# Attention weights normalized while TensorE turns them, by diagonal matrices that GpSimd builds

### What does this kernel compute?

```python
# NSA, two branches (selected blocks, window) and a compressed one, each with its own gate
o = sum(gate_b * softmax(q @ k_b.T + mask_b) @ v_b for b in branches)

# SWA: 16 meta keys, the previous and the own block of 128, a sink in the denominator
def sink_softmax(s, mask, sink):
    s = jnp.where(mask, s.astype(jnp.float32), NEG_INF_2)
    m = jnp.maximum(jnp.max(s, axis=-1, keepdims=True), sink)
    p = jnp.exp(s - m)
    return p / (jnp.sum(p, axis=-1, keepdims=True) + jnp.exp(sink - m))
```

### What was edited?

Before, VectorE multiplied the weights of a pair with the factors (NSA: reciprocal times gate; SWA: reciprocal), in two operations. Now it only forms the factors. GpSimd multiplies the identity with the four factors of a pair (two units, two query tiles) into four diagonal matrices, 128 x 512 in one operation. TensorE turns the weights by a matrix product with such a diagonal in place of the transpose by the identity. VectorE copies the odd unit of each pair out of PSUM (in SWA only in the last four rounds), ScalarE the even one.

```diff
+            for p in range(PAIRS):
+                pool.wait_ge(n_p, p + 1)
+                if p >= 2:
+                    pool.wait_ge(n_pt, 2 * p - 2)
+                pool.tensor_tensor(nD[p % 2], ident[:].unsqueeze(1).to_broadcast([P, 4, P]),
+                                   factors(p).unsqueeze(2).to_broadcast([P, 4, P]), ALU.mult).then_inc(diag_ok, 1)
...
             def turned(n):
-                pe.wait_ge(n_p, n // 2 + 1)
+                pe.wait_ge(diag_ok, n // 2 + 1)
...
-                for at_, src in ((0, 0), (P, P), (2 * P, 2 * P)):
-                    ins = nc.tensor.transpose(dst[:, at_:at_ + P], nP[:, n % 4, src:src + P], ident[:])
+                for at_, qt in ((0, 0), (P, 1), (2 * P, 1)):
+                    ins = nc.tensor.matmul(dst[:, at_:at_ + P], nP[:, n % 4, at_:at_ + P], nD[n // 2 % 2][:, 2 * (n % 2) + qt, :],
+                                           start=True, stop=True)
...
-                for n in (2 * p, 2 * p + 1):
-                    act.wait_ge(n_pt, n + 1)
-                    if n >= 4:
-                        act.wait_ge(n_o, n - 3)
-                    src = (acc[3], stat)[n % 2]
-                    nc.scalar.activation(nPT[:, n % 4, :], src[:, 0:384], ACT.Copy).then_inc(n_ptc, 1)
-                    if n < 8:
-                        nc.scalar.activation(npct[:, n // 4, n // 2 % 2, P * (n % 2):P * (n % 2) + P], src[:, 3 * P:4 * P], ACT.Copy).then_inc(n_cpt, 1)
+                act.wait_ge(n_pt, 2 * p + 1)
+                if p >= 2:
+                    act.wait_ge(n_o, 2 * p - 3)
+                nc.scalar.activation(nPT[:, 2 * p % 4, :], acc[3][:, 0:384], ACT.Copy).then_inc(n_ptc, 1)
+                if p < 4:
+                    nc.scalar.activation(npct[:, p // 2, p % 2, 0:P], acc[3][:, 3 * P:4 * P], ACT.Copy).then_inc(n_cpt, 1)
...
                 if p >= 2:
-                    dve.wait_ge(n_p, p - 1)
+                    dve.wait_ge(diag_ok, p - 1)
                 step(nc.vector.reciprocal(rec, nstat[:, 48 + 2 * first:52 + 2 * first]))
-                step(nc.vector.tensor_tensor(rec2, rec2, ngate[:, :, head:head + 5:4].rearrange("p q h -> p h q"), ALU.mult))
-                for qt in range(2):
-                    s = slice(P * qt, P * qt + P * (qt + 1))
-                    v = nP[:, first:first + 2, s]
-                    ins = nc.vector.tensor_tensor(v, v, rec2[:, :, qt:qt + 1].to_broadcast([P, 2, P * (qt + 1)]), ALU.mult)
-                ins.then_inc(n_p, 1)
+                nc.vector.tensor_tensor(rec2, rec2, ngate[:, :, head:head + 5:4].rearrange("p q h -> p h q"), ALU.mult).then_inc(n_p, 1)
+
+            def turned_out(p):
+                n = 2 * p + 1
+                dve.wait_ge(n_pt, n + 1)
+                if n >= 4:
+                    dve.wait_ge(n_o, n - 3)
+                ins = nc.vector.tensor_copy(nPT[:, n % 4, :], stat[:, 0:384])
+                if n < 8:
+                    ins = nc.vector.tensor_copy(npct[:, n // 4, p % 2, P:2 * P], stat[:, 3 * P:4 * P])
+                ins.then_inc(odd_copied, 1)
...
             for p in range(1, PAIRS):
                 normal(p)
+                turned_out(p - 1)
                 if p + 2 < PAIRS:
                     least(p + 2)
...
# SWA
+        def swa_pool_late(pool, step):
+            for p in range(KD):
+                pool.wait_ge(s_p, p + 1)
+                if p >= 2:
+                    pool.wait_ge(s_pm, p - 1)
+                pool.tensor_tensor(nD[p % 2], ident[:].unsqueeze(1).to_broadcast([P, 4, P]),
+                                   shares(p).unsqueeze(2).to_broadcast([P, 4, P]), ALU.mult).then_inc(diag_ok, 1)
...
-                    for d, s in ((0, META), (P, 144 + META), (2 * P, 144 + META + P)):
-                        ins = nc.tensor.transpose(acc[2 + h][:, d:d + P], sP[:, n % 4, s:s + P], ident[:])
+                    for d, s, qt in ((0, META, 0), (P, 144 + META, 1), (2 * P, 144 + META + P, 1)):
+                        ins = nc.tensor.matmul(acc[2 + h][:, d:d + P], sP[:, n % 4, s:s + P], nD[p % 2][:, 2 * h + qt, :], start=True, stop=True)
...
-                        v = sP[:, (2 * p + h) % 4, 144 * qt:144 * qt + META]
-                        if h == 0:
-                            ins = nc.tensor.transpose(stat[0:META, P * qt:P * qt + P], v, ident[:])
-                        else:
-                            ins = nc.tensor.matmul(stat[32:32 + META, P * qt:P * qt + P], v, ident[:], start=True, stop=True)
+                        ins = nc.tensor.matmul(stat[32 * h:32 * h + META, P * qt:P * qt + P], sP[:, (2 * p + h) % 4, 144 * qt:144 * qt + META],
+                                               nD[p % 2][:, 2 * h + qt, :], start=True, stop=True)
...
-                step(nc.vector.reciprocal(tot, tot))
-                for qt, (c, e, q) in enumerate(SQ):
-                    v = sP[:, 2 * p % 4:2 * p % 4 + 2, c:c + e]
-                    ins = nc.vector.tensor_tensor(v, v, tot.rearrange("p (h q) -> p h q", h=2)[:, :, qt:qt + 1].to_broadcast([P, 2, e]), ALU.mult)
-                ins.then_inc(s_p, 1)
+                nc.vector.reciprocal(tot, tot).then_inc(s_p, 1)
...
                 if p >= 2:
                     attn_lo(dve, p - 2, 3)
+                if p + 4 >= KD:
+                    turned_out(p)
                 dve.wait_ge(s_pm, p + 1)
```

More of the change, by code:

```diff
@@ L545, in build @@
         n_oc = sem("n_oc")
+        nD = [b[:].rearrange("p k t -> p (k t)")[:, 0:512].rearrange("p (n c) -> p n c", n=4) for b in (tu, th)]
+        diag_ok, odd_copied = sem("diag_ok"), sem("odd_copied")
         npc = scr[:, 0:1024].rearrange("p (h b n) -> p h b n", h=2, b=4)
@@ L633, in nsa_pool_late, with factors, copied @@
             pool.memset(npc, 0.0).then_inc(n_late, 1)
+            for p in range(PAIRS):
[4 more added lines that the diff above has]
+                                   factors(p).unsqueeze(2).to_broadcast([P, 4, P]), ALU.mult).then_inc(diag_ok, 1)
+        def factors(p):
+            return nstat[:, 56 + 4 * (p % 2):60 + 4 * (p % 2)]
+        def copied(n):
+            return (n_ptc, odd_copied)[n % 2], n // 2 + 1
         hidden = (acc[3], stat)
@@ L771, in turned @@
             def turned(n):
-                pe.wait_ge(n_p, n // 2 + 1)
+                pe.wait_ge(diag_ok, n // 2 + 1)
                 if n >= 2:
-                    pe.wait_ge(n_ptc, n - 1)
+                    pe.wait_ge(*copied(n - 2))
                 elif n == 1:
                     pe.wait_ge(n_vc, 4)
-                if 2 <= n < 10:
-                    pe.wait_ge(n_cpt, n - 1)
+                if n in (2, 4, 6, 8):
+                    pe.wait_ge(n_cpt, n // 2)
                 dst = (acc[3], stat)[n % 2]
-                for at_, src in ((0, 0), (P, P), (2 * P, 2 * P)):
-                    ins = nc.tensor.transpose(dst[:, at_:at_ + P], nP[:, n % 4, src:src + P], ident[:])
+                for at_, qt in ((0, 0), (P, 1), (2 * P, 1)):
+                    ins = nc.tensor.matmul(dst[:, at_:at_ + P], nP[:, n % 4, at_:at_ + P], nD[n // 2 % 2][:, 2 * (n % 2) + qt, :],
+                                           start=True, stop=True)
                 if n < 8:
@@ L801, in values @@
                         if part == 0:
-                            pe.wait_ge(n_ptc, n + 1)
+                            pe.wait_ge(*copied(n))
                             nc.tensor.matmul(dst[:, 0:SEQ], nvt[:, b, DH * g:DH * g + DH], nPT[:, n % 4, 0:SEQ], start=(b == 0 and j < 2), stop=False)
@@ L817, in nsa_pe @@
                 if p == 4:
-                    pe.wait_ge(n_cpt, 8)
+                    pe.wait_ge(n_cpt, 4)
+                    pe.wait_ge(odd_copied, 4)
                     for j in range(2):
@@ L1092, in normal @@
                 dve.wait_ge(n_exp, 4 * p + 4)
-                rec = nstat[:, 56 + 2 * first:60 + 2 * first]
+                rec = factors(p)
                 rec2 = rec.rearrange("p (h q) -> p h q", h=2)
                 if p >= 2:
-                    dve.wait_ge(n_p, p - 1)
+                    dve.wait_ge(diag_ok, p - 1)
                 step(nc.vector.reciprocal(rec, nstat[:, 48 + 2 * first:52 + 2 * first]))
-                step(nc.vector.tensor_tensor(rec2, rec2, ngate[:, :, head:head + 5:4].rearrange("p q h -> p h q"), ALU.mult))
-                for qt in range(2):
-                    s = slice(P * qt, P * qt + P * (qt + 1))
-                    v = nP[:, first:first + 2, s]
-                    ins = nc.vector.tensor_tensor(v, v, rec2[:, :, qt:qt + 1].to_broadcast([P, 2, P * (qt + 1)]), ALU.mult)
-                ins.then_inc(n_p, 1)
+                nc.vector.tensor_tensor(rec2, rec2, ngate[:, :, head:head + 5:4].rearrange("p q h -> p h q"), ALU.mult).then_inc(n_p, 1)
[8 more added lines that the diff above has]
+                ins.then_inc(odd_copied, 1)
             dve.wait_ge(n_mask, 4)
@@ L1124, in nsa_dve @@
                     attn_lo(dve, (p - 3) // 2)
+            turned_out(PAIRS - 1)
             attn_lo(dve, KD - 1)
```

(36 more changed lines are left out.)

### Where does the old version spend its time?

One profiled execution on the slowest core, in us unless ns is written; L12 is line 12 of the kernel. 1 busy time (PEld: TensorE's weight loads), 2 busy tenths in 40 slices (PEclk: granted clock), 3 DMA queues, 4 the chain that ended last, 5 costly groups with the idle time before them and its releaser, 6 DMA issues.

```text
span 1803.6 us, 33035 instructions
## 1 busy us (share of the span) xinstructions
PE 1754.6 (97%) x13528; PEld 1662.8 (92%) x13528; DVE 1224.4 (68%) x2050; ACT 915.9 (51%) x1612; POOL 111.4 (6%) x149
## 2 busy tenths in 40 slices
PE   7999999998899999999999999999999998999998
PEld 6999999888589998999999889999999997699998
DVE  7977786765877766766456467665677657767664
ACT  7655455533764454544445445444454445555452
POOL 2001320200010001000100010000000010000000
PEclk9999999998999999999999999999999998999999
DMA  5215656532035556555544234555455562145563
GB/s 174 82 36 176 234 185 199 189 129 71 1 118 186 188 188 209 168 173 175 191 136 152 73 116 154 175 175 190 139 186 185 189 201 94 47 152 188 187 192 125
DMA packets 76470, 276.36 MB, mean 153 GB/s; under 512 B 8672, under 2 KB 9824, under 8 KB 76192
## 3 DMA queue, kind: packets, MB, share of 16 engines
q1 hardware_dynamic: 75168, 270.57, 45.4%
q0 software_dynamic: 288, 2.30, 0.4%
q10 hardware_dynamic: 864, 1.38, 0.2%
HBM read 273.16 MB, written 1.05 MB: 152 GB/s over the span
## 4 chain that ended last, share of the span: by engine, by line
PE 85%; DVE 10%; DMA 2%; ACT 2%; issue 2%; ACTq 0%; DVEq 0%
PE acc L1917 43%; PE mix L1917 18%; PE acc L1913 5%; PE acc L1914 3%; DVE scr L409 3%; DVE wl L2203 2%; PE acc L1937 2%; DMA arrived<-in_w 1%; PE mix L2018 1%; PE stat L1968 1%; PE mix L1937 1%; PE mix L2009 1%; PE acc L2009 1%; PE mix L803 1%; PE acc L1959 1%
## 5 line engine op out<-in xcount | busy, mean ns | idle before, releaser
L2203 DVE TENSOR_TENSOR wl<-arrived,wh 128x1024 fp32r<-128x1024 f32 x514 | 636.4, 1238 | 392.4 <-ACT wh L2063 379.3
L2063 ACT ACTIVATE wh<-arrived 128x1024 fp32r<-128x1024 f32 x514 | 541.8, 1057 | 596.9 <-DMA arrived<-in_w 596.0
L1917 PE MATMUL acc<-xh,wh 128*128 128x256 f32 (+1 forms) x1504 | 431.6, 287 | 0.2
L1917 PE MATMUL acc<-xh,wl 128*128 128x256 f32 (+1 forms) x1504 | 428.5, 285 | 0.0
L1917 PE MATMUL acc<-xl,wh 128*128 128x256 f32 (+1 forms) x1504 | 428.2, 285 | 0.0
L1917 PE MATMUL acc<-hx,wh 128*128 128x256 f32 (+1 forms) x1664 | 302.9, 283 | 0.0
L1917 PEld LDWEIGHTS acc<-xh,wh 128*128 128x128 f32 x1504 | 285.8, 190 | 4.8 <-issue 3.5
L1917 PEld LDWEIGHTS acc<-xh,wl 128*128 128x128 f32 x1504 | 286.0, 190 | 0.0
L1917 PEld LDWEIGHTS acc<-xl,wh 128*128 128x128 f32 x1504 | 285.1, 190 | 0.2
L1917 PE MATMUL mix<-xh,wh 128*128 128x256 f32 (+1 forms) x960 | 274.4, 286 | 1.0 <-DVE wl L2203 0.9
L1917 PE MATMUL mix<-xh,wl 128*128 128x256 f32 (+1 forms) x960 | 272.8, 284 | 0.0
(11 more groups left out here) (452 smaller groups left out, 2247.0 us busy)
## 6 DMA issues: line engine op xcount, KB each, us to landing
arrived<-in_w SPq DMA_DIRECT2D x514, 512.0 KB, 3.4
scr<-in_cmp_w POOLq DMA_DIRECT2D x1, 2048.0 KB, 9.7
x<-in_x ACTq DMA_DIRECT2D x4, 272.0 KB, 7.9
out<-x SPq DMA_DIRECT2D x8, 128.0 KB, 1.8
par<-in_par ACTq DMA_DIRECT2D x1, 235.0 KB, 8.3
scr<-in_positions POOLq DMA_DIRECT2D x1, 128.0 KB, 7.5
scr<-in_cmp_w POOLq DMA_DIRECT2D x1, 32.0 KB, 10.4
scr<-in_w_gate POOLq DMA_DIRECT2D x1, 32.0 KB, 2.1
```

What stands on the lines that cost most here:

```text
L1917: ins = nc.tensor.matmul(bank(name, t)[:, 0:L - c], w_part[:, h.slot, w], v_part[:, k, c:], start=(k == 0 and w_part is wh and v_part is h ...
L2063: nc.scalar.activation(wh[:, h.slot, :], raw(h.slot), ACT.Copy).then_inc(w_hi, 1)
L2203: nc.vector.tensor_tensor(wl[:, h.slot, :], raw(h.slot), wh[:, h.slot, :].bitcast(F32), ALU.subtract).then_inc(w_lo, 1)
```

### What were the times without the change?

| | |
|---|---|
| median of 3 runs | 1806.71 us (1805.48 to 1806.76) |
| profiled execution, span | 1803.6 us |
| TensorE busy | 1754.6 us (97%) |
| VectorE busy | 1224.4 us (68%) |
| ScalarE busy | 915.9 us (51%) |
| GpSimd busy | 111.4 us (6%) |
| NSA rounds | about 452 to 508 us of the span |
| SWA rounds | about 1528 to 1574 us of the span |

### Faster or slower?

The changed kernel takes 1820.62 us (median of four, 1820.30 to 1826.58) against 1806.74 us before: 0.93% slower by the ratio of the runs, 95% interval 1.0067 to 1.0119. By the medians it is 13.9 us; the profiled executions differ by 15.2 us (span 1818.8 against 1803.6).

What follows compares the result with a forecast made beforehand. The prediction took TensorE to set the pace in steady NSA rounds (busy 15.24 of 16 us) and summed 5.4 - 1.5 + 2.6 = +6.5 us, giving 1813 us, range 1805 to 1821, with a 0.7 chance of slower.

Steps and rivals of the forecast that it cites:

- +5.4: Steady NSA rounds: net +0.5 us in each of about eleven, longer turning less the copy wait that goes.
- +2.6 (all of SWA): SWA: four q projection rounds +3.7, a wait absorbing that and about 1.9 more, last three rounds +3.6, last turning +0.9.
- the price of the turning in NSA: NSA round of six blocks: full f32 products in place of transposes add 6 x 0.115 = 0.69 us.
- GpSimd's latency: NSA: GpSimd's 512-column product, read as 1.39 us, fits the slack before factors and weights are needed.
- +3.9 forecast: All of NSA: +5.4 us in about eleven rounds, less 1.5 us that the opening rounds may save.
- 0.2 us of waiting a round: NSA: values' wait for ScalarE's 0.50 us copy goes, covered by the slower second unit while VectorE copies that unit.
- the opening rounds: First NSA rounds: held by VectorE and ScalarE, they may save 1.5 us.
- 0.9 forecast: SWA's last turning: +0.9 us.
- The rounds with the q projection: Four SWA rounds interleaved with the q projection: pure TensorE, 0.92 us a round of eight blocks, +3.7 us.
- A long wait of TensorE before the sixth turning: SWA, 1558.3 to about 1564: VectorE's multiplication ends it; no longer behind, it absorbs the 3.7 us and about 1.9 more.
- the last rounds: SWA's last three: 0.92 added, GpSimd's 1.39 us plus hand-off replaces about 1.1 of VectorE; +1.2 a round, +3.6.

### Why the slowdown was forecast, and why it is twice as large

**Main cause.** To turn a 128x128 block of weights TensorE now runs a full f32 product, two instructions with a weight load each, where it ran a transpose, one instruction; and TensorE already set the pace. With the transposes alone replaced by full f32 products with the identity, in the kernel before the change, the kernel took 12.7 us more (1815.60 against 1802.93, ratio 1.0086). With the transposes put back into the changed kernel, which leaves the normalization out of its result, the loss was gone (1804.88, ratio 1.001, interval 0.9994 to 1.0025). Turning an NSA pair, six blocks, went from 0.82 to 1.54 us, and the step from one pair's turning to the next, in the steady rounds behind the sixth turning, from 3.16 to 3.90: what was added stands in the step undiminished. VectorE's multiplications, which the change took away, were no bound there: with products on TensorE the step is 3.84 us with them (the kernel before with products alone) and without them (the changed kernel with ScalarE making all copies).

**The rest of the sum.** The timelines of those kernels, at the full clock, split what was added (us):

| stretch | products on TensorE | diagonals in place of VectorE's multiplications | odd copies by VectorE | whole | forecast |
|---|---|---|---|---|---|
| NSA, first to sixth turning | +2.22 | -1.07 | +3.03 | +4.18 | -1.5 |
| NSA, sixth turning to output projection | +6.77 | +0.01 | +0.75 | +7.53 | +5.4 |
| SWA, second to eighth turning | +2.54 | -0.02 | +0.42 | +2.94 | +2.6 (all of SWA) |

The whole is 14.7 us, and 11.5 of it are the products; by the medians the whole is 13.9 and, in a second set of runs, 14.1. VectorE's copies cost 4.2, three quarters of it in the opening NSA rounds. The diagonals give back 1.1, all of it in the first NSA round. By the medians more came back: the changed kernel with ScalarE's copies took 1812.76 us, 2.8 less than products alone; where the rest of that lies was not found.

**What the prediction had right.** The direction, the bound, and the price of the turning in NSA: 0.69 us a round was forecast, 0.72 measured. GpSimd's latency fits the slack of the steady NSA rounds. Its 6.5 us are half of the measured loss, and almost all that is missing lies in NSA: +3.9 forecast, 11.7 measured.

**The step that failed: what was to come back in NSA.** Two terms fell, the second the larger by far.

- It reckoned that 0.2 us of waiting a round would go, since the longer turning of the odd unit covers ScalarE's copy of the even one and VectorE copies the odd one; +0.5 net in eleven rounds. The step rose 0.74, more than the turning. The wait that it read stood in every second round only, 0.25 us there. In the timeline of the kernel before, two rounds lie between these lines:

```profile
482.81 0.81 PE L803 MATMUL mix<-scr 128*64 128x256 f32 x3 [0.25 <-ACT scr L922]
...
489.13 0.81 PE L803 MATMUL mix<-scr 128*64 128x256 f32 x3 [0.25 <-ACT scr L922]
```

That wait did go, as foreseen, and another took its place: the odd copy cannot start before the odd unit is turned, whichever engine makes it, and the odd unit's values need it. From the end of such a turning to the end of the pair's values it was about 1.5 us before the change and after it. With ScalarE making the odd copy, in 0.49 us against VectorE's 0.56, it was 1.44, and the step 3.84.
- It reckoned that the opening rounds, "held by VectorE and ScalarE", would save 1.5 us. From the first turning to the sixth they lost 4.2 (22.75 us before, 26.93 in the profile at full clock). But from the second to the fifth turning TensorE had been busy for all but 0.14 us of each round (3.30 of 3.44, and 4.16 of 4.30), so these rounds were bound by TensorE, too: the second to the third turning went from 3.44 to 4.32 us, 0.61 by the products and 0.27 by a wait for VectorE's copies, of which these rounds have two each. And where VectorE does hold the first round, its new copy stands in the same queue, behind a minimum search, the split of a streamed weight tile (L2244) and the next pair's factors. The timeline of the changed kernel shows the odd unit turned at 454.0 and copied from 456.3 on, with TensorE waiting for it:

```profile
453.76 0.27 PE L801 MATMUL stat<-ident,scr 128*128 128x128 f32 x1
...
454.88 1.22 DVE L2244 TENSOR_TENSOR wl<-arrived,wh 128x1024 fp32r<-128x1024 f32 x1
...
456.31 0.55 DVE L1121 COPY scr<-stat 128x384 f32<-128x384 f32 x1
456.78 0.28 DVE L1123 COPY scr<-stat 128x128 f32<-128x128 f32 x1
457.11 0.43 PE L819 MATMUL mix<-scr 128*64 128x256 f32 x1 [1.65 <-DVE scr L1123]
```

With ScalarE copying all units, the first step is 5.88 us in place of 7.07 (6.94 before the change): the microsecond that VectorE's lost multiplications could give there exists, and the copy in its queue takes it away. The sixth round tells the same: the copy and a minimum search stand ahead of the low halves of two heads' outputs (the remainders of their split into two operands), for which TensorE waits, and moving the low halves ahead of the search cut the step from 6.03 to 4.67 us.

**SWA came out near the sum, for other reasons.** +2.6 was forecast for all of it. Measured are +2.9 between the second and the eighth turning and +0.7 behind the eighth (0.9 forecast); the first round has a fallen clock in every profile and cannot be compared. The rounds with the q projection rose 0.48 us each in place of 0.92, because the turned meta weights became cheaper (0.31 us) while the main ones rose 0.78. A long wait of TensorE before the sixth turning, in which VectorE was taken to be behind, was to absorb their cost and 1.9 us more. It was misread: TensorE had turned the fifth pair at 1558.15, before the wait, and VectorE's work in it starts from a product that TensorE ended at 1558.33 and for which VectorE had stood idle for 0.76 us. A later TensorE only shifts that wait, and the step rose from 6.10 to 6.55 us. In the last rounds GpSimd's product took 1.04 us in place of the 1.39 read from another operation, against 1.09 of VectorE's that went: +0.54 a round, not +1.2.

**The price of one block.** Six transposes take 0.65 us, 0.108 each; nine full f32 products of the same shape take 2.01 us, 0.223 each, or 536 cycles of 2.4 GHz for 128 columns, at full granted clock. The Trainium skill, "FP8 and Floating Point Precision", section TensorE Precision Notes, counts four passes of the array for a true FP32 product. The trace agrees: 536 cycles are 4.2 times 128. The Trainium skill, "TensorE: Matmul & The Clock Gate", section Terms, has transpose mode four times faster for FP32; here a transpose takes half of the product's time, and the measurement decides.

### What carries over to other kernels?

A product with a diagonal in place of a transpose makes a scaling free only where the two cost the same on TensorE or TensorE has time to spare; here the f32 transpose was half the price (0.108 against 0.223 us), so the change moved work from an engine with slack to the one that set the pace. Before counting a copy's wait as saved by another engine, see when its data is there and what stands ahead of it in that engine's program: here a copy of 0.55 us started 2.3 us after its data was there, because VectorE had other work first. A group's mean is no price either, before one has looked at its spread: the 1.39 us stood for operations of 1.04 to 1.91 us. Terms that give time back want the same proof as terms that cost it, a row that shows the wait and the event that would end it sooner.

### What did the runs show of the hardware?

- TensorE's granted clock fell to half (0.50, the 1.2 GHz level) for some 3 us (477 to 480 us of the span) after a wait of 2.3 us for VectorE in one profile of the changed kernel, and stayed at 2.4 GHz after the same wait in another; the round took 7.66 and 6.03 us. The Trainium skill, "TensorE: Matmul & The Clock Gate", section What's actually happening, says that the gate looks at activity on a clock of its own that does not start with the kernel, so that the same kernel pays differently from run to run; the two profiles agree. Such a difference of 1.6 us belongs to no part of a change. A fall to 0.50 in one SWA round of one profile (1571.4 to 1574.7 us, with products by the identity) made that round 1.0 us longer, and no other kernel's profile has it there.
- Four products with 16 stationary columns that write PSUM partitions from 0 and from 32 on (eight instructions, L1710) took about 0.55 us together, as long as two of them that write from 32 on had taken in the kernel before, beside 0.31 for the two transposes. The Trainium skill, "TensorE: Matmul & The Clock Gate", section Part 3: Packing small matmuls, describes products in separate column groups of the array as concurrent; this trace agrees.
- GpSimd's 128x512 f32 product took 1.04 us in every one of its 24 executions in the changed kernel. The 1.39 us of a product of the same shape earlier in the kernel is a mean of eight: five took 1.04 to 1.11 us and three 1.91. The three ran while VectorE worked on tensor-by-tensor operations that were longer than elsewhere, too: one of 128x256 took 1.27 us there (L2268 of the kernel before) and 0.41 a few microseconds on. That the two engines hinder each other there is the likely reading; no run was made to show it.
